# FFN depthwise-conv taps moved from ScalarE to VectorE, with lagged norm sums and an earlier x load, in a two-layer hybrid decoder

**Trace summary.** How to read it: one execution, slowest core, us unless ns; L and a number is a source line. 1 busy time by engine, 2 the same in 40 slices (tenths; PEclk the granted TensorE clock), 3 DMA queues, 4 the chain that set the end, 5 groups by cost and what they waited for, 6 DMA issues and landing times.

```text
span 2991.3 us, 36249 instructions; the slowest of 8 cores (2959.3 to 2991.3 us)
## 1 busy us (share of the span) xinstructions
PE 2146.0 (72%) x9138; PEld 857.2 (29%) x9312; DVE 1622.7 (54%) x2301; ACT 1695.4 (57%) x2535; POOL 581.2 (19%) x552
## 2 busy tenths in 40 slices
PE   6157777676778767678778866976778777776457
PEld 2023223222233222223224322432233223222122
DVE  4157672376734766335762766376735667433441
ACT  2144674356765678763553467566775579753331
POOL 0011221112221222220120022112321123220110
PEclk9568898789889988899889989998999889988877
DMA  9978558884455211232325222522124211232232
GB/s 184 152 129 170 131 102 153 174 161 131 102 141 143 113 57 66 64 117 98 134 79 195 101 107 71 182 99 99 66 94 144 85 57 59 68 117 103 102 143 86
DMA packets 54869, 342.39 MB, mean 114 GB/s; under 512 B 6576, under 2 KB 7472, under 8 KB 30256
## 3 DMA queue, kind: packets, MB, share of 16 engines
q1 hardware_dynamic: 51696, 290.77, 29.1%
q0 software_dynamic: 2976, 49.29, 12.5%
HBM read 346.32 MB, written 87.03 MB: 145 GB/s over the span
## 4 chain that ended last, share of the span: by engine, by line
PE 38%; ACT 17%; DVE 15%; issue 14%; DMA 11%; SPq 1%; another core or an unknown queue 1%; POOL 1%; DVEq 1%; ACTq 1%; POOLq 0%
PE ps L875 12%; PE ps L886 8%; DVE gv L1277 4%; DVE gv L1273 4%; PE ps L777 4%; ACT u L1007 3%; DMA xs<-xl 3%; PE ps L743 3%; ACT lt L1015 3%; ACT pt L1023 2%; PE ps L832 2%; ACT sqr L913 2%; PE ps L859 2%; DMA wb<-s_in 2%; PE ps L828 2%
## 5 line engine op out<-in xcount | busy, mean ns | idle before, releaser
L875 PE MATMUL ps<-h,wb 128*128 128x512 bf16 x2736 | 734.9, 417 | 259.6 <-DVEq L1286 193.1
L1330 POOL TENSOR_SCALAR u<-u 128x1024 f32<-128x1024 f32 (+2 forms) x320 | 321.9, 1006 | 1679.7 <-ACT u L1007 1679.6
L1240 DVE TENSOR_TENSOR at<-u,pt 128x1024 bf16<-128x1024 f32 (+2 forms) x320 | 344.3, 1077 | 443.8 <-ACT pt L1023 422.7
L875 PEld LDWEIGHTS ps<-h,wb 128*128 128x128 bf16 x2816 | 276.7, 104 | 676.8 <-issue 454.2
L1023 ACT ACTIVATE pt<-ps 128x1024 f32<-128x1024 f32 (+2 forms) x320 | 287.1, 897 | 294.7 <-PE ps L832 292.2
L1152 DVE SCALAR_TENSOR_TENSOR acc<-hc,pvec,acc 128x512 f32<-128x512 f32 x480 | 378.7, 838 | 5.7 <-DVE gv L1277 5.7
L1273 DVE SCALAR_TENSOR_TENSOR gv<-ps,pvec,gv 128x511 f32<-128x511 f32 x352 | 262.8, 747 | 191.3 <-ACT gv L1044 177.4
L886 PE MATMUL ps<-actb,wb 128*128 128x512 bf16 x1361 | 336.9, 404 | 11.5 <-POOL actb L1342 5.4
L1342 POOL TENSOR_TENSOR actb<-gv 128x512 bf16<-128x512 f32 x176 | 231.2, 1330 | 570.4 <-ACT gv L1051 432.5
L1015 ACT ACTIVATE lt<-u 128x1024 f16<-128x1024 f32 (+2 forms) x320 | 296.0, 925 | 54.4 <-POOL u L1330 54.1
L743 PE MATMUL ps<-sqr,onesR 128*128 128x512 f32 x240 | 123.8, 550 | 262.5 <-ACT sqr L913 261.0
(11 more groups left out here) (89 smaller groups left out, 1808.8 us busy)
## 6 DMA issues: line engine op xcount, KB each, us to landing
wb<-s_up SPq DMA_DIRECT2D x88, 1024.0 KB, 4.9
wb<-s_down SPq DMA_DIRECT2D x64, 704.0 KB, 4.6
wb<-s_in SPq DMA_DIRECT2D x35, 1024.0 KB, 7.8
s_up<-w_up POOLq DMA_DIRECT2D x22, 1024.0 KB, 15.1
xp<-x SPq DMA_DIRECT2D x8, 2048.0 KB, 17.5
wb<-s_out SPq DMA_DIRECT2D x16, 1024.0 KB, 5.5
xp<-xs SPq DMA_DIRECT2D x8, 2048.0 KB, 9.4
xs<-xp SPq DMA_DIRECT2D x7, 2048.0 KB, 7.2
```

The lines of the kernel that those rows point to most:

```text
L875: ins = pe.matmul(bank(s.bank), lhsT=wv[:, k, c:c + 128], rhs=h[:, k, :], start=(k == 0), stop=(k == 7))
L1240: dve.tensor_tensor(out=at[t.n % NA][:, :, t.c0:512], in0=u[t.n % NU][:, :, t.c0:512], in1=pt[t.n % NP][:, :, t.c0:512], op=ALU.mult).then ...
L1330: pool.tensor_scalar(out=ap, in0=ap, scalar1=U_MAX, scalar2=0.0, op0=ALU.min, op1=ALU.max).then_inc(u_ok, 1)
```

**Timings so far.**

| | before |
|---|---|
| time, median of 3 runs (lowest to highest) | 2984.11 us (2981.2 to 2996.06) |
| the profiled execution: its time, and its span on the slowest core | 2992.96 us, 2991.3 us |
| TensorE busy, of matmuls | 2146.0 us, 72% |
| VectorE busy | 1622.7 us, 54% |
| ScalarE busy | 1695.4 us, 57% |
| GpSimd busy | 581.2 us, 19% |
| chain of waits by engine | PE 38%, ACT 17%, DVE 15%, issue 14%, DMA 11% |

**Task.**

```python
for l in range(2):                                   # S = 2048, D = 1024, D_FF = 2816
    h = rmsnorm(x, g_mix[l])
    a_val, a_gate, b_u, b_v, c_q, c_k, c_v = split(h @ w_in[l])
    y_a = conformer_conv(a_val, a_gate, ...)         # GLU, causal depthwise conv of width 31, LayerNorm, silu
    y_b = chunked_sgu(b_u, b_v, ...)
    y_c = stick_breaking_attention(c_q, c_k, c_v)    # 8 heads of 64, causal
    y = concatenate([_rms(y_a), _rms(y_b), _rms(y_c)]) * g_out[l]
    x = x + y @ w_out[l]
    h = rmsnorm(x, g_ffn[l])
    up = causal_dwconv(h @ w_up[l], ffn_conv_w[l], ffn_conv_b[l])   # width 3: three taps and a bias
    gate, val = split(up)
    x = x + (silu(gate) * val) @ w_down[l]
return rmsnorm(x, g_final)
```

**Modification.**

- All three FFN taps and the halo copy are done by VectorE from PSUM; ScalarE no longer reads the banks of the up groups. The first tap waits itself for its buffer to be free.
- The matmul that sums a square is put into the list when the next square, or the row that uses the sum, is added (`flush_sum`); there are three square buffers in place of two.
- The buffers u are four in place of three. To make room, the x tiles of the down stage (xl) lie in two of the buffers gv, and the rows rs are two in place of three.
- The final norms of three panels begin one step in at their squares, their loads are issued ahead of the last output projection, and only 11 of each 15 up steps take a step of a norm.
- The second x panel is loaded right after the first norm, ahead of the list's other DMAs of the first input projection, and the casts are spread otherwise over panels 0 to 3.

```diff
-NU, NL, NP, NA = 3, 3, 2, 2
+NU, NL, NP, NA, NSQ = 4, 3, 2, 2, 3
+    def flush_sum(self):
+        if self.sum:
+            self.add("sum", **self.sum)
+        self.sum = None
-    def square(self, kind, **f):
+    def square(self, kind, first, last, slot, **f):
+        self.flush_sum()
         self.add(kind, sq=self.n_sq, **f)
+        self.sum = dict(sq=self.n_sq, slot=slot, first=first, last=last)
         self.n_sq += 1
     def rs(self, row, slot, scale, done):
+        self.flush_sum()
...
 def fin_steps(p):
     for n in range(3):
-        p.add("xfload", q=4 + n, n=n)
+        yield from norm_steps(p, 4 + n, "fin", ("spare", n), p.spare(ZB + n % 2))
+        if n == 0:
+            p.add("xfload", q=6, n=2)
         yield
-        yield
-        yield from norm_steps(p, 4 + n, "fin", ("spare", n), p.spare(ZB + n % 2))
...
-            if n_beat[0] % (3 if q == 2 else 2) == 0:
+            if n_beat[0] % (2 if q == 1 else 3) == 0:
                 cast_next()
...
     src = load_panel(p, 0, "in")
+    run(norm_in_steps(p, 0, src))
+    src = load_panel(p, 1, "in")
     p.add("keep")
-    run(norm_in_steps(p, 0, src))
...
         if q == 0:
-            src = load_panel(p, 1, "in")
...
+                if q == 1 and k % 4 == 0:
+                    cast_next()
...
-                if q == 0 and k in (5, 11, 17):
+                if q == 0 and k in (5, 13):
                     cast_next()
...
+        if not more:
+            for n in range(2):
+                p.add("xfload", q=4 + n, n=n)
...
-    for _ in ffn_up_steps(p, NQ - 1):
-        next(fin, None)
+    for k, _ in enumerate(ffn_up_steps(p, NQ - 1)):
+        if k % 15 >= 4:
+            next(fin, None)
...
+    def xl(q, n):
+        return gv[(22 * q + 18 + n % 2) % NG][:, 0, :]
...
-            def up(f):
-                q, g, which, s = f["q"], f["g"], f["which"], f["slot"]
-                n = 22 * q + g
-                ch = g + 22 * which
-                if n >= NG:
-                    act.wait_ge(mul_done, n - NG + 1)
-                if g == 0 and which == 0:
-                    act.wait_ge(hfix_done, q + 1)
-                act.wait_ge(bank_full[s.bank], s.full)
-                act.activation(out=halo[:, which, g, :], in_=bank(s.bank)[:, 510:512],
-                               func=AF.Copy).then_inc(t0_done, 1)
-                act.activation(out=gv[n % NG][:, which, :], in_=bank(s.bank), func=AF.Identity,
-                               scale=pv(q, PV_FW + 3 * ch + 2), bias=pv(q, PV_FB + ch)).then_inc(t0_done, 1)
...
             def taps(f):
...
-                dve.wait_ge(t0_done, 2 * (44 * q + 2 * g + which) + 2)
+                t = 7 * n + 3 * which
+                if n >= NG:
+                    dve.wait_ge(mul_done, n - NG + 1)
...
+                dve.wait_ge(bank_full[s.bank], s.full)
+                dve.tensor_scalar(out=dst[:, which, :], in0=bank(s.bank), scalar1=pv(q, PV_FW + 3 * ch + 2),
+                                  scalar2=pv(q, PV_FB + ch), op0=ALU.mult, op1=ALU.add).then_inc(tap_done, 1)
+                dve.tensor_copy(out=halo[:, which, g, :], in_=bank(s.bank)[:, 510:512]).then_inc(halo_done, 1)
+                dve.wait_ge(tap_done, t + 1)
                 dve.scalar_tensor_tensor(out=dst[:, which, 1:512], in0=bank(s.bank)[:, 0:511],
...
             def xlload(f):
                 n = f["n"]
                 sp.wait_ge(x_stored, 16 * f["xst"])
+                sp.wait_ge(mul_done, 22 * f["q"] + 20)
```

More of the change, by code:

```diff
@@ L95, in __init__ @@
         self.n_rs = 0
-        self.rs_done = [None] * 3
+        self.rs_done = [None] * 2
         self.n_h = 0
@@ L172, in norm_steps @@
     for m in range(8):
-        p.square("normsq", m=m, slot=s, source=source)
+        p.square("normsq", m == 0, m == 7, s, m=m, source=source)
         yield
@@ L243, in sgu_steps @@
     for c in range(2):
-        p.square("sg5", q=q, c=c, slot=s)
+        p.square("sg5", c == 0, c == 1, s, q=q, c=c)
     yield
-    r = p.rs(2, s, 1.0 / 256, ("ysgu", 2 * (q + 1)))
+    r = p.rs(1, s, 1.0 / 256, ("ysgu", 2 * (q + 1)))
     yield
@@ L262, in conv_tail_steps @@
     for c in range(2):
-        p.square("ct1", q=q, c=c, slot=s)
+        p.square("ct1", c == 0, c == 1, s, q=q, c=c)
     yield
@@ L271, in conv_tail_steps @@
     for c in range(2):
-        p.square("ct5", q=q, c=c, slot=s)
+        p.square("ct5", c == 0, c == 1, s, q=q, c=c)
     yield
@@ L282, in yc_steps @@
     for k in range(4):
-        p.square("yc0", q=q, k=k, slot=s)
+        p.square("yc0", k == 0, k == 3, s, q=q, k=k)
     yield
-    r = p.rs(2, s, 1.0 / 512, ("yatt", 4 * (q + 1)))
+    r = p.rs(1, s, 1.0 / 512, ("yatt", 4 * (q + 1)))
     yield
@@ L318, in ffn_up_steps @@
                 p.late_bank = s.bank
-                p.late = [("taps", dict(q=q, g=g, which=which, slot=s))]
+                p.late = [("taps", dict(q=q, g=g, which=which, slot=s, xl=p.n_xl))]
                 if which == 1:
@@ L594, in build @@
     xp = alloc("xp", [128, 8, 512], F32)
-    xl = [alloc("xl%d" % i, [128, 512], F32) for i in range(2)]
     u = [alloc("u%d" % i, [128, 2, 512], F32) for i in range(NU)]
@@ L604, in build @@
     acc = alloc("acc", [128, 2, 512], F32)
-    sqr = [alloc("sqr%d" % i, [128, 512], F32R) for i in range(2)]
-    rs = [alloc("rs%d" % i, [128, 512], F32) for i in range(3)]
+    sqr = [alloc("sqr%d" % i, [128, 512], F32R) for i in range(NSQ)]
+    rs = [alloc("rs%d" % i, [128, 512], F32) for i in range(2)]
     yc = alloc("yc", [128, 4, 512], F32)
@@ L685, in build @@
         hfix_done = sem("hfix_done")
-        t0_done = sem("t0_done")
+        halo_done = sem("halo_done")
         tap_done = sem("tap_done")
@@ L736, in setup, with add_square @@
                 ins.then_inc(bank_full[s.bank], 1)
-            def add_square(f, n, first, last):
-                s = f["slot"]
-                if first:
+            def add_square(f):
+                s, n = f["slot"], f["sq"]
+                if f["first"]:
                     take(s)
                 pe.wait_ge(sq_ready, n + 1)
[L743 to L753, removed]
+                pe.matmul(bank(s.bank), lhsT=onesR[:, :], rhs=sqr[n % NSQ][:, :], start=f["first"],
+                          stop=f["last"]).then_inc(sq_used, 1)
             def win(f):
@@ L887, in down @@
                 ins.then_inc(bank_full[s.bank], 1)
-            do = {"setup": setup, "normsq": normsq, "ct1": two_squares, "ct5": two_squares, "sg5": two_squares,
-                  "yc0": yc0, "win": win, "ct0": ct0, "sg3": sg3, "zu": zu, "w": w, "v": v, "wout": wout, "up": up,
+            do = {"setup": setup, "sum": add_square, "win": win, "ct0": ct0, "sg3": sg3, "zu": zu, "w": w, "v": v, "wout": wout, "up": up,
                   "down": down}
@@ L910, in square_of @@
             def square_of(src, n):
-                if n >= 2:
-                    act.wait_ge(sq_used, n - 1)
-                act.activation(out=sqr[n % 2][:, :], in_=src, func=AF.Square).then_inc(sq_ready, 1)
+                if n >= NSQ:
+                    act.wait_ge(sq_used, n - NSQ + 1)
+                act.activation(out=sqr[n % NSQ][:, :], in_=src, func=AF.Square).then_inc(sq_ready, 1)
             def normsq(f):
@@ L1049, in silu @@
                     n = 22 * f["q"] + g
-                    act.wait_ge(tap_done, 5 * n + 5)
+                    act.wait_ge(tap_done, 7 * n + 7)
                     act.activation(out=gv[n % NG][:, 0, :], in_=gv[n % NG][:, 0, :],
@@ L1054, in _ @@
             do = {"setup": setup, "normsq": normsq, "rs": rs_row, "win": win, "ct1": ct1, "ct4": ct4, "ct5": ct5, "sg1": sg1,
-                  "sg5": sg5, "yc0": yc0, "zu": zu, "zl": zl, "w": w, "ycev": ycev, "up": up, "silu": silu}
+                  "sg5": sg5, "yc0": yc0, "zu": zu, "zl": zl, "w": w, "ycev": ycev, "silu": silu}
             for kind, f in plan.steps:
@@ L1224, in sg7 @@
                     dve.scalar_tensor_tensor(out=yT[:, 2 + c, :], in0=ug[:, c, :], scalar=pv(q, PV_GO + 2 + c),
-                                             in1=rs[2][:, :], op0=ALU.mult, op1=ALU.mult).then_inc(ysgu_done, 1)
+                                             in1=rs[1][:, :], op0=ALU.mult, op1=ALU.mult).then_inc(ysgu_done, 1)
             def yc2(f):
@@ L1232, in yc2 @@
                     dve.scalar_tensor_tensor(out=yT[:, 4 + k, :], in0=yc[:, k, :], scalar=pv(q, PV_GO + 4 + k),
-                                             in1=rs[2][:, :], op0=ALU.mult, op1=ALU.mult).then_inc(yatt_done, 1)
+                                             in1=rs[1][:, :], op0=ALU.mult, op1=ALU.mult).then_inc(yatt_done, 1)
             def a(f):
@@ L1253, in hfix_row @@
                 if q:
-                    dve.wait_ge(tap_done, 5 * 22 * q)
-                    dve.wait_ge(t0_done, 2 * 44 * q)
+                    dve.wait_ge(tap_done, 7 * 22 * q)
+                    dve.wait_ge(halo_done, 44 * q)
                 if q % 4 == 0:
@@ L1271, in taps @@
                 dst = gv[n % NG]
```

(26 more changed lines are left out.)

**Predicted.** The prediction took VectorE to become the limit in the seven up stages with attention, and its 132 us as the last one's floor. It summed 35 - 50 - 10 - 30 = -55 to 2930 us, between 2855 and 3005.

**Outcome.** Slower: a run takes 1.9% more time than it did.

The changed kernel is slower: the ratio of its time to the kernel before is 1.0189, 95% interval 1.0138 to 1.0239. Its two undisturbed runs took 3040.72 and 3043.56 us; in three others the cores of one die ran at a lower granted clock and the kernel took 3083 to 3180 us, and the ratio leaves these out. The forecast was 2930 us, between 2855 and 3005.

A forecast was written before the change was run, and what follows sets the result against it.

The forecast's parts named there:

- The price of the move per group: FFN up stages: VectorE gets about 0.85 us more per up group, 37 us per stage of 44 groups.
- its own two terms: FFN up groups on VectorE: first tap 691 ns, like another pass from PSUM; halo copy 173 ns, like ScalarE's.
- the sum over the seven stages: Seven up stages with attention: VectorE becomes the limit, short stages stretch, the longest may shrink; 35 us lost together.
- ScalarE's relief: Up stages: ScalarE loses 42 us each and no longer blocks attention behind an up matmul; the longest stage may shrink.
- The last up stage: Eighth up stage, final norms without attention: lagged sums and a spread norm give 150 us expected, a gain of about 50.
- The start: Kernel start: everything stands 34 us until the second x lands behind the casts; the earlier load returns 30.
- The lag of the sums: Outside the last up stage: lagging the sums of squares returns 10 us of the waits on the path.
- the floor there: Last up stage: VectorE's 95 + 37 = 132 us of work is the least the stage can take.
- The way to slower that the forecast named: Mixed stages: full in-order VectorE delays attention and conv taps, 20 us each, gains partly come; 3020 us; slower 0.18.
- all of the forecast gains: Gains in the sum: 50 us in the last up stage, 10 from the lag elsewhere, 30 at the start.

**Why the prediction was wrong.**

The main cause of the measured slowdown is VectorE's added work in the seven FFN up stages that run beside attention. With the first tap and the halo copy put back on ScalarE and the rest of the change kept, the kernel took 2837 us; with the change it took 3041 and 3044. So the move cost about 205 us. The rest of the change was worth about 150 us and would have won alone. Moved alone into the kernel before, the same two passes cost about 160 us (3145 us).

**The price of the move per group was a little low.** The forecast put 0.85 us more on VectorE per up group (its own two terms, 691 and 173 ns, make 0.86). The trace shows one group's passes back to back. This is VectorE's timeline before, from one second tap (L1273) to the operation after the group:

```profile
1775.84 0.75 DVE L1273 SCALAR_TENSOR_TENSOR gv<-ps,pvec,gv 128x511 f32<-128x511 f32 x1
1776.70 0.75 DVE L1277 SCALAR_TENSOR_TENSOR gv<-ps,pvec,gv 128x510 f32<-128x510 f32 x1
1777.65 1.30 DVE L1152 SCALAR_TENSOR_TENSOR acc<-hc,pvec,acc 128x512 f32<-128x512 f32 x1 [0.20 <-DVE gv L1277]
```

and this after, from the first tap (L1274):

```profile
2178.28 0.81 DVE L1274 TENSOR_SCALAR gv<-ps,pvec 128x512 f32<-128x512 f32 x1
2179.00 0.15 DVE L1276 COPY halo<-ps 128x2 f32<-128x2 f32 x1
2179.19 0.75 DVE L1278 SCALAR_TENSOR_TENSOR gv<-ps,pvec,gv 128x511 f32<-128x511 f32 x1
2180.04 0.75 DVE L1282 SCALAR_TENSOR_TENSOR gv<-ps,pvec,gv 128x510 f32<-128x510 f32 x1
2181.07 0.75 DVE L1146 SCALAR_TENSOR_TENSOR acc<-hc,pvec,acc 128x512 f32<-128x512 f32 x1 [0.27 <-DVE gv L1282]
```

A group takes 1.81 us before and 2.79 after, 0.98 more, or 43 us per stage of 44 groups where the forecast had 37. That alone would have been a small error.

**The term that failed is the sum over the seven stages.** The forecast added 37 us of VectorE's work to each, saw that VectorE was then busy for 151 us of a stage that had lasted 157, called it the limit, and still charged only 35 us for all seven. It took the time in which VectorE was not busy as room for the new work, and hoped that ScalarE's relief would shorten the longest stage. Measured from the first up to the first down matmul, the seven stages grew from 1227.5 to 1435.7 us, by 208. VectorE's busy time in them grew by 274 us, and the time in which it was not busy shrank only from 409 to 343.

In the short stage, that of panel 3, there was less room than the forecast read: its window began 20 us ahead of the first up matmul. Between the first and the last up matmul VectorE was busy for 98.5 of 136.0 us, and 37 more leave nothing. Most of its idle time there was waiting, in its taps (gv), for ScalarE's first tap, and hardly any was waiting, in attention's product (at), for the exponential (pt; total, times, longest):

```profile
DVE gv L1273 <- ACT gv L1044: 24.3, 15, 4.9
...
DVE at L1240 <- ACT pt L1023: 1.1, 2, 0.7
```

After the move it waited there for the up matmuls instead, and little:

```profile
DVE gv L1274 <- PE ps L884: 7.9, 5, 4.0
```

Of the 28 us in which it was not busy, 17 were short gaps between its own operations, 9 before. It was the limit there, as the forecast said, but a limit has its price: the stage got 27 us longer, from the first to the last up matmul.

In a long stage, that of panel 6, VectorE's idle time was waiting for attention. VectorE works through its list in order. Its wait for the exponential was 47.6 us before and still 34.9 after:

```profile
DVE at L1240 <- ACT pt L1023: 47.6, 18, 6.6
```

```profile
DVE at L1234 <- ACT pt L1031: 34.9, 14, 6.1
```

In 31 of these 34.9 us a bank that an up group had already filled stood waiting for its first tap behind that product of attention. The Trainium skill, "PSUM — Partial Sum Buffer", section "Engine vs sequencer instructions", calls VectorE's queue strict FIFO; these waits agree with it.

Of the 208 us 21 are not the two passes', since they stay when the passes are put back on ScalarE, all of them in the first up stage. There TensorE then waited 25.9 us for weight tiles, behind DMAs that were busy for 0.95 of the stage, where before they were for 0.55; the casts that the change puts there fit that, but no run isolated them. The other 187 are the move's, about 27 per stage.

Two runs from either side tie that to VectorE's time and not to what the move did to orders. Leaving the third tap out, with all else as in the change, took 234 us off VectorE's busy time in the seven stages and 216 off their length. Letting VectorE repeat the first tap and the halo copy while ScalarE kept doing them put 264 us on its busy time and 220 on the stages. Nor did the work of draining one bank get longer: it is 173 + 781 ns on ScalarE and 1.81 us on VectorE before, 2.76 us together, and 2.79 us after. It all lies on one engine now. TensorE's granted clock is not the cause either: in the stage of panel 3 it was 0.87 of full speed before and 0.88 after. In that of panel 6 it fell from 0.92 to 0.83, but with VectorE repeating the passes the up matmuls of this stage took nearly as long, 218 us against 220, at 0.88.

**ScalarE's relief was overrated.** The forecast had the longest stage, that of panel 6, perhaps shrink, because ScalarE would no longer stand behind an up matmul. That stage grew from 200.1 to 236.5 us. Over the kernel its 381 us of waits for up matmuls are gone, but its waits for VectorE at SiLU grew from 38 to 572 us. The two engines wait for each other in turn, as here in the stage of panel 6: ScalarE stands at SiLU (L1045) for VectorE's taps, only then come the exponential's table and the exponential (L1031), and VectorE's product (L1234) stands for that:

```profile
2574.47 0.63 ACT L1045 ACTIVATE gv<-gv 128x512 f32<-128x512 f32 x1 [5.77 <-DVE gv L1288]
...
2575.12 1.28 ACT L1031 ACT_TABLE_LOAD   x1
...
2576.41 1.02 ACT L1031 ACTIVATE pt<-ps 128x1024 f32<-128x1024 f32 x1
...
2577.54 1.23 DVE L1234 TENSOR_TENSOR at<-u,pt 128x1024 bf16<-128x1024 f32 x1 [3.16 <-ACT pt L1031]
```

The relief is worth about 34 us of the seven stages: that much more they took when ScalarE kept its passes and VectorE repeated them, a run in which VectorE also waits for ScalarE before each group. Putting SiLU one group later in the changed kernel returned 30 us of them.

**The gains came, and were larger together than forecast.** The last up stage, forecast to get 50 us shorter, got 45 shorter. The start, forecast at 30, gave 40. The lag of the sums was put at 10 us elsewhere; the stages outside these lost 72 us, of which the seven later output projections, timed to the first up matmul, gave 38. TensorE's waits for squares fell by 127 us over the kernel: by 53 of 66 in the last up stage, by 44 before the first up matmul, by 29 in the projections and down stages, and by 1 in the seven stages. So at the waits themselves the lag gave at most 29 of the 72 us; what gave the others was not tried apart.

Loss and gains were thus both put too low, the loss by 173 us and the gains by 67, and it is luck that the second error hid a part of the first.

**The move did not help the last stage within the change.** The forecast read 132 us of VectorE's work as the floor there, and VectorE was indeed busy for 132 of the 155.2 us. With the two passes put back on ScalarE it was busy for 93 us and the stage took 127.8; with VectorE repeating them it took 155.8. So there too VectorE's time had become the limit once the sums no longer held TensorE.

The way to slower that the forecast named, each stage with attention stretched by 20 us because VectorE is in order and full, is what happened, at 30 us each. Its other half, gains that only partly come, did not. Its sum did not come out either: seven times 20 us against all of the forecast gains, 90 us, is 50 us of loss, more than the 36 that its 3020 us stand for.

**What to carry to other kernels.**

The time in which an in-order engine stands idle inside a stage is not room: see first what it waits for. Where that engine then heads the chain, price moved work at most of its length: here 38 us more of VectorE's busy time per stage cost 27 us when the passes were moved and 31 when they were repeated, and 33 us less returned 31. Work should go to the engine whose time the stage follows last, and a bundle of changes should be split by stage, since 150 us of gain hid in a kernel that became slower.

**What the runs showed of the hardware.**

A tensor_scalar with two scalars per partition, from a 128x512 f32 PSUM bank to f32 in SBUF, took 807 ns on VectorE. In the same kernel a cast of such a bank to bf16 took 685 ns, a tensor_tensor that also read an SBUF tile 691, and a scalar_tensor_tensor with an SBUF tile 686 with a constant as its scalar (L1155) and 748 with a scalar per partition (L1203):

```profile
L1132 DVE CAST kT<-ps 128x512 bf16<-128x512 f32 x32 | 21.9, 685 | 71.3 <-PE ps L786 71.3
...
L1203 DVE SCALAR_TENSOR_TENSOR mixed<-ps,pvec,bsb 128x512 f32<-128x512 f32 x16 | 11.6, 748 | 2.1 <-PE ps L806 1.0 <-issue 0.4
...
L1155 DVE SCALAR_TENSOR_TENSOR acc<-ps,acc 128x512 f32<-128x512 f32 x16 | 10.3, 686 | 12.2 <-PE ps L795 11.8 <-DVE gv L1282 0.3
...
L1142 DVE TENSOR_SCALAR acc<-hc,pvec 128x512 f32<-128x512 f32 x16 | 8.0, 543 | 1.0 <-DVEq L1086 0.3
```

These rows suggest about 60 ns for each scalar per partition: 685 to 691 without one, 748 with one, 807 with two. No run varied the scalars alone. The tensor_scalar with two scalars from SBUF (L1142) took 543 ns. The Trainium skill, "VectorE: DVE Perf Modes", section "Why PSUM operands drop a tier", says that an f32 operand in PSUM allows no faster mode; the 543 against 807 ns agree.
